# Four cached rows in the retention stage and four in the differential stage, in place of five and three

**Profiler page.** One profiled execution on the slowest core, in us unless ns is written; L12 is line 12 of the kernel. 1 busy time (PEld: TensorE's weight loads), 2 busy tenths in 40 slices (PEclk: granted clock), 3 DMA queues, 4 the chain that ended last, 5 costly groups with the idle time before them and its releaser, 6 DMA issues. The chain is left out here.

```text
span 1775.9 us, 28357 instructions
## 1 busy us (share of the span) xinstructions
PE 1591.1 (90%) x8308; PEld 1184.5 (67%) x8308; DVE 1012.5 (57%) x1819; ACT 647.3 (36%) x1819; POOL 1009.8 (57%) x1927
## 2 busy tenths in 40 slices
PE   5868899999989996899999999999998997599999
PEld 1236666666666764677777778777786775476886
DVE  2459877568487533666645667445667664235421
ACT  2232232232232231355554566545553465210100
POOL 4649868668486435885538777565688564200000
PEclk9989999999999998999999999999999998799999
DMA  8665677776767656573447443375346415344341
GB/s 293 230 202 185 212 237 247 259 247 226 260 201 249 212 172 220 197 236 104 152 155 244 164 156 130 137 243 173 119 163 216 144 37 174 98 154 145 122 136 61
DMA packets 188058, 324.88 MB, mean 183 GB/s; under 512 B 17441, under 2 KB 84138, under 8 KB 179698
## 3 DMA queue, kind: packets, MB, share of 16 engines
q1 hardware_dynamic: 137970, 205.55, 36.1%
q10 hardware_dynamic: 46864, 109.10, 17.7%
q0 software_dynamic: 3072, 8.43, 1.2%
HBM read 278.48 MB, written 44.53 MB: 182 GB/s over the span
## 5 line engine op out<-in xcount | busy, mean ns | idle before, releaser
L598 POOL TENSOR_TENSOR s_ring<-s_ring,s_q_row 128x1024 f32<-128x1024 f32 x128 | 306.2, 2406 | 109.7 <-DMA s_ring<-in_cache_k 59.8
L1640 PE MATMUL s_z<-g_w_hi,g_h_tile 128*128 128x512 f32 x512 | 222.1, 434 | 23.3 <-PEq L780 10.3
L1104 PE MATMUL s_z<-g_w_hi,s_h_hi 128*128 128x512 f32 x512 | 221.9, 433 | 21.5 <-DVE s_h_lo L1003 10.9
L1389 ACT ACTIVATE s_p<-s_sc,s_neg_max 128x1024 f32<-128x1024 f32 (+4 forms) x192 | 167.7, 877 | 128.9 <-DVE s_neg_max L1564 101.0
L1106 PE MATMUL s_z<-g_w_hi,s_h_lo 128*128 128x512 f32 x512 | 204.9, 400 | 0.0
L1642 PE MATMUL s_z<-g_w_hi,g_h_tile 128*128 128x512 f32 x512 | 203.8, 398 | 0.0
L1105 PE MATMUL s_z<-g_w_lo,s_h_hi 128*128 128x512 f32 x512 | 203.3, 397 | 0.0
L1641 PE MATMUL s_z<-g_w_lo,g_h_tile 128*128 128x512 f32 x512 | 202.4, 395 | 0.0
L1689 PE MATMUL s_o<-s_v,s_aT 128*128 128x128 f32 x1088 | 156.6, 285 | 4.7 <-ACT s_aT L1370 4.5
L605 DVE TENSOR_REDUCE s_scores<-s_ring 128x16 f32<-128x1024 f32 x128 | 151.3, 1210 | 10.5 <-POOL s_ring L598 9.9
L1689 PEld LDWEIGHTS s_o<-s_v,s_aT 128*128 128x128 f32 x1088 | 142.6, 199 | 10.3 <-ACT s_aT L1370 7.1
(11 more groups left out here) (239 smaller groups left out, 3353.2 us busy)
## 6 DMA issues: line engine op xcount, KB each, us to landing
s_ring<-in_cache_k SPq DMA_DIRECT2D x256, 256.0 KB, 3.5
s_ring<-in_cache_v SPq DMA_DIRECT2D x256, 256.0 KB, 3.4
g_h_tile<-h_split_scratch ACTq DMA_DIRECT2D x64, 1024.0 KB, 5.5
w_raw<-in_w_in SPq DMA_DIRECT2D x8, 2048.0 KB, 10.0
x_in<-in_x_prompt SPq DMA_DIRECT2D x16, 512.0 KB, 6.3
s_table<-c_rope_ret ACTq DMA_DIRECT2D x64, 128.0 KB, 3.9
s_w_raw<-in_w_in ACTq DMA_DIRECT2D x32, 256.0 KB, 4.1
u_scratch<-s_gate POOLq DMA_DIRECT2D x32, 256.0 KB, 4.0
```

Of the source, the lines that this page charges most:

```text
L598: pool.tensor_tensor(slot[:], slot[:], bc(R.q_row[:].unsqueeze(1), [P, 2, 512]), ALU.mult).then_inc(R.keys_times_q, 1)
L1104: pe.matmul(b[:], hi[:, c, :], g.w_hi[:, wc, :], start=(wc == 0), stop=False)
L1389: act.activation(dst, score_bank[e % 2][:, 0:w], ACT.Exp, bias=neg_max[a % 2][:, m:m + 1], scale=-1.0, accum_out=sums[a % 2][:, m, u:u + 1 ...
L1640: pe.matmul(z_bank[:], hi, g.w_hi[:, c, :], start=(c == 0), stop=False)
```

**Timings so far.**

| | us |
|---|---|
| time, median of 3 runs (lowest to highest) | 1779.09 (1778.38 to 1781.48) |
| the profiled execution's own time | 1777.7 |
| its span in the profile | 1775.9 |
| TensorE busy with matmuls | 1591.1 (90% of the span) |
| VectorE busy | 1012.5 (57%) |
| GpSimd busy | 1009.8 (57%) |
| ScalarE busy | 647.3 (36%) |

**Task.**

```python
past_k = cache_k[l][page_table].reshape(DEC_BATCH, past, H_DIFF, 2, DH_DIFF)   # 8 x 4096 x 4 x 2 x 64, f32
past_v = cache_v[l][page_table].reshape(DEC_BATCH, past, H_DIFF, DV_DIFF)      # 8 x 4096 x 4 x 128, f32
k_all = jnp.concatenate([past_k.astype(dk.dtype), dk], axis=1)
v_all = jnp.concatenate([past_v.astype(dv.dtype), dv], axis=1)
o_diff = diff_attend(dq, pos_s, k_all, k_pos_s, v_all, lam)

def diff_attend(q, q_pos, k, k_pos, v, lam):
    s = jnp.einsum('bqhcd,bkhcd->bhcqk', q, k).astype(jnp.float32) * (DH_DIFF ** -0.5)
    ...
    p = jax.nn.softmax(s, axis=-1)
    a = p[:, :, 0] - lam * p[:, :, 1]
    return jnp.einsum('bhqk,bkhe->bqhe', a, v.astype(jnp.float32))
```

**Change tried.** Row counts, plans of both stages and one ring depth change; the code that carries them out stays as it is. The first number of `Rows` is the first row that the differential stage takes, the second the depth of its ring (256 KB loads, two to a buffer). The ring of the retention stage stays at seven. In a plan, `spread(first, counts)` says how many pairs of key pages (or steps of two pairs of value pages) fall in each slot from `first` on, in proportion; the number between is the slot at which the keys end.

```diff
-RET_VALUES = [1, 1, 1, 1, 1, 1, 2]
-RET_PLAN = [(spread(0, [2, 3, 3, 2, 3, 3]), 5, spread(10, RET_VALUES))] + [
-    (spread(end - 11, [2, 1, 2, 2, 2, 1, 1, 1, 1, 1, 0, 2]), end, spread(end + 5, RET_VALUES))
-    for end in (17, 29, 41, 53)]
+RET_PLAN = [
+    (spread(0, [2, 2, 1, 2, 1, 2, 1, 2, 1, 2]), 9, spread(14, [1] * 8)),
+] + [(spread(end - 11, [2, 1, 1, 2, 1, 1, 2, 1, 1, 2, 1, 1]), end, spread(end + 5, [1] * 8)) for end in (23, 37, 51)]
 DIFF_PLAN = [
-    (spread(0, [2, 2, 1, 2, 1, 2, 1, 2, 1, 2]), 9, spread(14, [1, 0, 1, 1, 1, 1, 1, 1, 1])),
-    (spread(23, [2, 1, 2, 1, 2, 1, 2, 1, 0, 1, 2, 1]), 34, spread(39, [1] * 8)),
-    (spread(48, [1, 2, 1, 2, 1, 2, 1, 2, 1, 2, 1]), 58, spread(63, [1, 1, 2, 2, 1, 1])),
+    (spread(0, [2, 1, 2, 1, 2, 1, 2, 1, 1, 2, 1]), 10, spread(15, [1, 1, 1, 1, 1, 1, 1, 1])),
+    (spread(12, [2, 1, 1, 1, 1, 1, 1, 1, 1, 2, 2, 2]), 24, spread(29, [1, 1, 1, 1, 1, 1, 1, 1])),
+    (spread(27, [1, 1, 1, 1, 1, 2, 2, 2, 1, 2, 1, 1]), 39, spread(44, [1, 1, 1, 1, 1, 1, 1, 1])),
+    (spread(42, [1, 1, 1, 1, 1, 1, 2, 2, 2, 2, 1, 1]), 54, spread(59, [1, 1, 1, 1, 1, 2, 1])),
 ]
-DIFF_ROWS = Rows(5, 3, DIFF_PLAN, SLOTS)
+DIFF_ROWS = Rows(4, 4, DIFF_PLAN, SLOTS)
```

**Predicted.** TensorE was taken to bound both stages. Retention -17 us, the added row's products and waits +15 us and the end of the differential stage -6 us gave -8 to -9 us: 1770 us, between 1757 and 1784 us.

**After the run.** Change in run time: +9.7%.

| | before, us | changed, us |
|---|---|---|
| time, median (lowest to highest) | 1778.82 (1778.38 to 1781.48), 4 runs | 1954.95 (1942.66 to 1957.04), 4 runs |
| the profiled execution's own time | 1777.7 | 1954.39 |
| its span | 1775.9 | 1952.3 |

The changed kernel is slower: ratio 1.0972, 95% interval 1.0926 to 1.1019.

The account below looks back on a forecast made before the run.

Parts of the forecast that it names:

- Retention: Retention stage: ends about 17 us earlier, from 8.3 us of value products, about 4 us of spread keys, 5 us of waits.
- The deeper ring: End of the differential stage: with earlier last-row values, most of the 7.5 us wait for values goes, about 6 us.
- The fourth row in the differential stage: Differential stage: one more row costs 15 us, 8.8 us of products and about 6 us of new waits for transposes.
- The other side named: Differential slots lack room, 16 us idle, end wait stays, retention gives back 10 us: 1794 us; slower given 0.21.

**Why the prediction was wrong.**

The change moves one cached row from retention to the differential stage. It was forecast at 1770 us, 9 us faster, and took 1955 us, 176 us slower.

**Retention: right in its sum, in part by luck.** It was forecast to end 17 us earlier: 8.3 us of one row's value products, 4 us because the first row's keys are spread over more slots, and 5 us off waits such as the 21.8 us ahead of the inner products. It ended 18.6 us earlier, by 9.3 us of TensorE's busy time and 9.3 us of idle time. But the wait that was named did not shrink (22.3 us after); what went were 12.8 us of transposes waiting for GpSimd, which the forecast did not name. 8.3 of these lay in the 65 us (150 to 215 us) around the first rows; there TensorE's idle time fell by 7.7 us.

**The deeper ring: right by itself, half right in the changed kernel.** With the last row's earlier values it was to remove most of a 7.5 us wait for values late in the differential stage, some 6 us. Given to the old kernel alone, the deeper ring removed that wait and made it some 10 us faster (ratio 0.9949, 0.9919 to 0.9979). In the changed kernel 4.35 us of it stayed.

**The fourth row in the differential stage: the step that failed.** It was priced at 15 us: 8.8 us of products and 6 us of new waits for transposes, from old stretches with and without keys. New waits for pages of values stood in it at nothing; they came to 93 us (100.5 in place of 7.5), and the stage grew by 194.7 us. With the row's work unchanged and the waits for loads largely taken away (a ring of six, weight loads moved to ScalarE, a second buffer for the query row) TensorE is busy 798.9 us in that stage against 785.3 before, at the same granted clock of 0.96, so the row itself is 14 us of TensorE in place of 8.8. The waits for transposes did not rise in the changed kernel (29.5 us in place of 35.7). So the price of the work came out near 15 us, but not term by term. What the forecast did not look at is what the plan puts into one slot. In the old differential plan no slot takes keys of one row and values of another, so nothing read from that stage could price it. The old retention plan has 24 slots that do, at 0.0 us of waits for values, but on a ring of seven buffers; the change brought the same overlap into a stage with four. The new differential plan has 24 such slots, and they and the two slots behind shared stretches grew by 209 us in sum, while the other 37 of the 63 measured became 10 us shorter.

**The main cause, shown.** In these slots three or four ring entries, a pair of pages each, fall due in one slot, and the ring has four buffers. Loads are issued in the plan's order by SyncE, and a buffer of keys is free only when VectorE has summed it, a slot later than GpSimd took it. So the values of a slot are loaded when the slot is nearly over, and TensorE, which takes them at a fixed place, waits: 100.5 us in place of 7.5. Of the 19 waits 18, with 96 us, lie in these 24 slots. Two runs attack the cause from its two sides: two more buffers with the plan kept brought the kernel from 1955 to 1873 us, and a plan that keeps keys and values in different slots, with four buffers kept, to 1828 us. The bytes are the same in both, and the waits fall to 26.9 and 3.7 us; so it is when the loads go out that makes them late. While TensorE waits the DMA engines can be nearly full, 0.92 of the first half of a wait of 10.5 us, and what that adds to a wait that has begun was not separated. With six buffers the slots with three entries are back within 2.6 us in sum (from 50.9); those with four entries are not (84.6 to 44.6 us).

**The second part, shown.** What waits in SyncE's program holds up all that stands behind it there. The loads of the next head's weights came late (38.3 us of TensorE's waits for split weights); issued by ScalarE they came in time, for 24 us with four buffers (one execution) and 31 to 36 us with six (1873 to 1837 us). The load of the next row's query waits for the last keys of the row before, and behind it stood the stores of new keys and values, which free ScalarE's buffers; a second query buffer gave another 33 us (1837 to 1804 us).

**The clock.** TensorE was busy 838.1 us in the changed stage and 798.9 us for the same matmuls when most waits were gone; the difference, 39 us, came with the granted clock, 0.89 in place of 0.96. So of the 194.7 us by which the stage grew, 141.8 us are idle time, some 39 us are slower matmuls after it, and 14 us the row's work.

**The other side named** was a slower kernel of 1794 us, by 16 us of idle time in slots too full for the fourth row's work. The direction was this one, the mechanism and the size were not.

**Left open.** The kernel with six buffers, the weight loads on ScalarE and the second query buffer is still 30 us above the one before it was measured beside (1774.7 us). Its ten slots with four entries are 41 us longer than before, part of which other slots make good; TensorE's seven waits for values that are left, 24.7 us, all lie in these slots, so six buffers are still too few there or the loads still go out late. A ring of seven or eight in this stage, or a plan with at most three entries a slot, was not run. The kernel whose plan keeps keys and values apart is 48 us above; the transposes' waits rose there by 12 us (37.3 to 49.4), but its packing of the keys was not separated from the rest.

**What to carry to other kernels.**

When streams of different consumers share one ring in a fixed order, count the ring entries that fall due in one step of the loop, and how many steps later the slowest consumer frees them. Here, with keys freed a step late, four buffers were too few for steps that mix the two streams, six were enough for three entries a step and not quite for four, and the retention stage had no such wait with seven. Rows of an old plan price a new overlap only if they have it on the same ring: here one stage had it on seven buffers at no cost, and the other had none. And a load that may wait should not stand ahead of stores and loads that others need: moving the issue to another engine, and buffering its target twice, were together worth 62 to 69 us here, against some 80 us for two more buffers.

**What the runs showed of the hardware.**

The size of the clock's part was not expected. After the 4.66 us in which TensorE stood still in slot 19 of the changed kernel (920.8 to 925.4 us, no products) the value products ran, and the products behind them went at half the clock and then at the full one (busy time by stretch: its limits and length, busy time of PE, PEld, DVE, ACT and POOL, then the granted clock, DMA share and GB/s):

```profile
927.25:930.80 3.55, 3.55 (x12) 2.84 (x9) 0.00 (x0) 0.00 (x0) 0.00 (x0) 0.50 0.00 0
931.30:934.00 2.70, 2.70 (x17) 2.28 (x16) 1.73 (x3) 0.00 (x0) 0.00 (x0) 1.00 0.00 0
```

The granted clock 0.50 is the 1.2 GHz level, 1.00 the 2.4 GHz one; a 512-column product lasts 0.63 us at the lower, 0.39 to 0.40 us at the upper. With nineteen waits for values in the stage, and others, its mean clock was 0.89 in place of 0.96. The Trainium skill, in "TensorE: Matmul & The Clock Gate", Part 1, says that the clock has two such levels, that the throttled one is the default and that activity releases it. These rows agree on the levels, with 0.50 and 1.00, and the full one came back while products ran.

Moving the issue of 24 weight loads of 256 KB from SyncE to ScalarE was worth 24 to 36 us. The Trainium skill, in "DMA: Bandwidth & Descriptors", "Issuing engines are not separate DMA queues", says that issuing from several engines saves only the time of the issue. The trace agrees as far as the transfers go: a load took 5.2 us from issue to landing in the changed kernel when SyncE issued it and 6.7 us when ScalarE did, in the median, so the transfers themselves gained nothing. What was saved here is the time for which the issuing program waits on semaphores of other loads.
